# An encoder block on one core: the k chunk is loaded and split earlier, the norm row is made between k blocks, and constant products stand before the first gathered rows

**Profile.** One profiled execution on the slowest core, in us unless ns is written; L12 is line 12 of the kernel. 1 busy time (PEld: TensorE's weight loads), 2 busy tenths in 40 slices (PEclk: granted clock), 3 DMA queues, 4 the chain that ended last, 5 costly groups with the idle time before them and its releaser, 6 DMA issues.

```text
span 1479.4 us, 21548 instructions
## 1 busy us (share of the span) xinstructions
PE 1446.2 (98%) x8416; PEld 733.1 (50%) x8416; DVE 597.9 (40%) x1034; ACT 322.9 (22%) x467; POOL 90.2 (6%) x194
## 2 busy tenths in 40 slices
PE   7999999999999999999999999999999999999997
PEld 6878778987684333333333333333333333333333
DVE  4234565535345443233432334323333332334326
ACT  6054677423240111011110101101011010011103
POOL 0011110000001010000000000000000000000000
PEclk9999999999999999999999999999999999999999
DMA  9011142433248999999999999999999999999995
GB/s 345 6 58 58 58 171 87 170 98 134 115 181 330 332 401 404 408 393 409 403 407 409 401 412 401 407 403 409 409 402 409 408 408 410 401 409 409 409 415 223
DMA packets 96395, 463.14 MB, mean 313 GB/s; under 512 B 8354, under 2 KB 8387, under 8 KB 63587
## 3 DMA queue, kind: packets, MB, share of 16 engines
q1 hardware_dynamic: 91426, 451.92, 77.0%
q0 software_dynamic: 3328, 9.44, 2.3%
q10 hardware_dynamic: 1600, 1.21, 0.3%
HBM read 456.26 MB, written 7.34 MB: 313 GB/s over the span
## 4 chain that ended last, share of the span: by engine, by line
PE 82%; DMA 13%; SPq 2%; DVE 2%; issue 1%; ACT 1%; DVEq 0%; POOLq 0%; ACTq 0%
PE psum L1143 24%; PE psum L670 18%; DMA ring<-in_w_gu 13%; PE psum L1212 12%; PE psum L1151 8%; PE psum L1113 4%; PE psum L1221 3%; PE psum L891 2%; PE psum L849 2%; SPq L594 1%; PE psum L710 1%; PE psum L1195 1%; PE psum L1104 1%; PE psum L977 1%; PE psum L998 1%
## 5 line engine op out<-in xcount | busy, mean ns | idle before, releaser
L1143 PE MATMUL psum<-ring,MIX 128*64 128x512 f32 x2048 | 460.5, 598 | 7.1 <-DMA ring<-in_w_gu 6.5
L1143 PEld LDWEIGHTS psum<-ring,MIX 128*64 128x64 f32 x2048 | 141.0, 137 | 295.4 <-issue 289.8
L2326 DVE TENSOR_TENSOR X<-X,psum 128x1024 f32<-128x1024 f32 x60 | 73.3, 1221 | 263.5 <-PE psum L1113 245.3
L670 PE MATMUL psum<-ring_split,H_hi 128*128 128x512 f32 (+1 forms) x448 | 132.4, 380 | 2.0 <-DVE MIX_lo L1716 1.7
L1212 PE MATMUL psum<-ring,RGb 128*64 128x512 f32 x512 | 120.0, 601 | 0.0
L1151 PE MATMUL psum<-ring,MIX 128*32 128x512 f32 x1024 | 119.4, 597 | 0.0
L1212 PE MATMUL psum<-ring,A 128*64 128x512 f32 x512 | 117.6, 599 | 0.3 <-DVE X L2326 0.3
L1643 ACT ACTIVATE y_hi<-psum,KDb 64x512 fp32r<-64x512 f32 x62 | 42.3, 682 | 296.4 <-PE psum L1212 296.0
L2313 DVE TENSOR_SCALAR H<-psum,KDb 16x256 f32<-16x256 f32 x64 | 30.6, 478 | 161.9 <-PE psum L1212 161.2
L670 PEld LDWEIGHTS psum<-ring_split,H_hi 128*128 128x128 f32 x448 | 81.9, 190 | 18.0 <-issue 2.5
L1705 DVE TENSOR_TENSOR ring_split<-ring,ring_split 128x2048 fp32r<-128x2048 f32 x30 | 67.4, 2287 | 40.3 <-ACT ring_split L1366 40.1
(11 more groups left out here) (347 smaller groups left out, 1668.5 us busy)
## 6 DMA issues: line engine op xcount, KB each, us to landing
ring<-in_w_gu SPq DMA_DIRECT2D x128, 2048.0 KB, 21.9
ring<-in_w_down SPq DMA_DIRECT2D x128, 1024.0 KB, 21.4
ring<-in_w_in SPq DMA_DIRECT2D x5, 2048.0 KB, 9.0
ring<-in_w_out SPq DMA_DIRECT2D x2, 2048.0 KB, 7.7
ring<-in_w_mk SPq DMA_DIRECT2D x2, 2048.0 KB, 7.9
ring<-in_w_mv SPq DMA_DIRECT2D x2, 2048.0 KB, 8.0
ring<-in_w_mq SPq DMA_DIRECT2D x2, 2048.0 KB, 7.8
ring<-in_w_mo SPq DMA_DIRECT2D x2, 2048.0 KB, 8.5
```

The costliest lines, as they stand in the source:

```text
L670: ins = mm(dst, lhsT=lhs(a, k), rhs=rhs(b, k), start=n == 0 and j == 0, stop=n == KT - 1 and j == 2)
L1143: last = mm(psum[h:h + CS, SET[b][u], :], lhsT=xs[b][:, k, 0:CS], rhs=gu_w(c)[:, k2, a:a + 512], start=k == 0, stop=k == KT - 1)
L2326: v.tensor_tensor(X[:, i, :], X[:, i, :], psum[:, 6:8, :].rearrange("p a b -> p (a b)"), ALU.add)\
```

**Old kernel.**

| | before |
|---|---|
| median of 3 runs | 1479.72 us |
| profiled execution, its own time | 1481.09 us |
| its span in the trace | 1479.4 us |
| PE (TensorE matmul) busy | 1446.2 us, 98% |
| DVE (VectorE) busy | 597.9 us, 40% |
| ACT (ScalarE) busy | 322.9 us, 22% |
| HBM traffic | 313 GB/s over the span |
| chain that ended last | PE 82%, DMA 13% |

**Computes.**

```
h = rmsnorm(x, g_mix)                       # x: 512 x 1024
proj = h @ w_in                             # qs, ks, vs: 512 columns each
o_sb = stick_breaking_group(qs, ks, vs)     # 8 heads
... gated linear attention, w_out, memory attention ...
x = x + moe_ffn(rmsnorm(x, g_ffn), ...)     # top 4 of 32 experts
y = rmsnorm(x, g_final)
```

**Change tried.** The k chunk is loaded in two halves ahead of the x rows, the first half with a semaphore of its own. ScalarE splits k before it squares the x rows; VectorE splits it before it copies the norm row. TensorE makes the norm row after the first two k blocks, in the bank of the fourth, and holds the fourth k block until VectorE has copied it. Bank `R` goes from the plan of banks, so that each later block's place in its pool of banks moves by one. Before the wait for the first gathered rows, `keep_clock(5)` issues five products of constants into bank 2.

```
 def plan_banks():
     plan = Banks()
-    plan.add(("R",), "dve")
...
         def wait_chunk(eng, name, u):
-            wait_slot(eng, *SPLITS[name][0:2])
+            if (name, u) == ("k", 0):
+                eng.wait_ge(s_khalf, 16)
+            else:
+                wait_slot(eng, *SPLITS[name][0:2])
...
-            for i in range(TT):
-                sp.dma_start(x_first[:, i, :], x[0, i * P:(i + 1) * P, :]).then_inc(s_x[i], 16)
             for n, (s, src, after) in enumerate(LOADS):
...
+                if n == 1:
+                    for u in range(2):
+                        ks = slice(4 * u, 4 * u + 4)
+                        sp.dma_start(slot(s)[:, ks, :], src[:, ks, :]).then_inc(s_w[s] if u else s_khalf, 16)
+                    for i in range(TT):
+                        sp.dma_start(x_first[:, i, :], x[0, i * P:(i + 1) * P, :]).then_inc(s_x[i], 16)
+                    continue
...
-                if part == 3:
-                    pe.wait_ge(s_const, 1)
-                    pe.wait_ge(s_r0, 1)
-                    b = begin(("R",))
-                    for i in range(TT):
-                        last = mm(b[:, i * P:(i + 1) * P], lhsT=rstd[:, i:i + 1].broadcast_to([P, P]),
-                                  rhs=ident[:, :], start=True, stop=True)
-                    done(last)
...
+            def rstd_rows():
+                pe.wait_ge(s_const, 1)
+                pe.wait_ge(s_r0, 1)
+                for i in range(TT):
+                    last = mm(bank(("ks", 3))[:, i * P:(i + 1) * P], lhsT=rstd[:, i:i + 1].broadcast_to([P, P]),
+                              rhs=ident[:, :], start=True, stop=True)
+                last.then_inc(s_rfill, 1)
+
             for j in range(4):
                 wait_split("k")
+                if j == 2:
+                    rstd_rows()
+                if j == 3:
+                    pe.wait_ge(s_rrow, 1)
                 b = begin(("ks", j))
                 done(contract_split(b, chunk_cols("k", j * P, P), all_rows))
...
             pe.wait_ge(s_first, 1)
+            keep_clock(5)
             pe.wait_ge(s_xrow, 16)
             x_transpose(0, 0, True)
...
+            split_chunk_hi("k")
             act.wait_ge(s_eps, 1)
             for i in range(TT):
                 act.wait_ge(s_x[i], 16)
                 ch.inc(go(x_first[:, i, :], x_first[:, i, :], ACT.Square, accum_out=ssq[:, i:i + 1]))
             ch.wait()
             power_half(rstd[:, 0:TT], ssq[:, 0:TT], D).then_inc(s_r0, 1)
-            split_chunk_hi("k")
...
-            wait_filled(dve, ("R",))
-            took(("R",), v.tensor_copy(rstd_row, bank(("R",))))
-            dve.wait_ge(s_dve_took, n_took[0])
+            split_chunk_lo("k")
+            dve.wait_ge(s_rfill, 1)
+            v.tensor_copy(rstd_row, bank(("ks", 3))).then_inc(s_rrow, 1)
+            dve.wait_ge(s_rrow, 1)
             dve.wait_ge(s_r0, 1)
...
             for j in range(4):
                 by_token(("qs", j), qsT[:, j, :], 0.125)
-            split_chunk_lo("k")
```

More of the change, by code:

```diff
@@ L356, in build @@
         s_q = [sem(f"q_quarter_loaded_{q}") for q in range(3)]
+        s_khalf = sem("first_half_of_k_chunk_loaded")
+        s_rfill = sem("rstd_rows_multiplied")
+        s_rrow = sem("rstd_row_ready")
         s_qhi = sem("even_q_quarter_hi_ready")
```

**After the run.** The edit saved 0.67% of the run time.

| | before | after |
|---|---|---|
| median | 1479.70 us (4 runs, 1477.71 to 1479.88) | 1469.24 us (4 runs, 1468.13 to 1470.72) |
| profiled execution, its own time | 1481.09 us | 1469.91 us |
| its span in the trace | 1479.4 us | 1467.2 us |
| PE (TensorE matmul) busy | 1446.2 us | 1440.7 us |
| chain that ended last | PE 82%, DMA 13% | PE 85%, DMA 12% |

The kernel is faster by 10.5 us: ratio 0.9933, 95% interval 0.9916 to 0.9950, which is 7.4 to 12.4 us. The profiled executions are one of each kernel; their own times differ by 11.2 us and their spans by 12.2 us.

What follows compares the result with a forecast made beforehand. The prediction took TensorE, busy for 98% of the span, to set the end; 1479.7 us less 7.9 at the k blocks and 0.5 at the gather gave 1471.3 us, range 1468.6 to 1474.5.

Steps and rivals of the forecast that it cites:

- The 7.9 us at the start: Start of the k blocks: TensorE's 5.9 us wait and 2.0 us of low clock behind it go.
- this lead goes through: From the k blocks to the items: TensorE has nearly no gaps, so all later work moves up too.
- The way to a slower kernel: Items' weight loads fall out of step, waits grow from 7 to about 20 us, ending at 1484 us; slower 0.03.
- k is loaded ahead of the x rows: Start: k lands some 5.4 us earlier, near 21 us, and its split ends near 25 us, before the q products end.
- The norm row only moves: Norm row's matmuls: two k blocks run before them; rstd ready near 28 us, over 10 us early.
- The constant products ahead of the gather: Gather: five products fill 1.37 us idle, cost at most 0.1 us; 0.5 us counted of 1.7 us low clock.

**Why the prediction was right, and what it had wrong.**

The prediction said 1471.3 us (1468.6 to 1474.5), 8.4 us less than before, and the kernel takes 1469.24 us, 10.5 us less. The main cause of the gain is that k is split at once on ScalarE and VectorE, ahead of the square sums, the norm row and the q blocks. TensorE waited 5.94 us for the lo part of k and then worked at half clock for some microseconds; now it goes from the q products into k at 29.67 us without a wait and at full clock, and the v blocks end 8.12 us earlier.

1. *The 7.9 us at the start, as 5.9 us of wait and 2.0 us of low clock: right.* The v blocks ended at 82.42 us and now end at 74.30. The granted clock from 37 to 46 us went from 0.78 to 1.00. The claim that this lead goes through held: it is 8.14 us at the block that starts at 139.23 us in the kernel before. The way to a slower kernel that the prediction named, weight loads of the items that fall out of step, did not come: TensorE waited 6.1 us for them behind the gather, against 6.5 before.

2. *The reason it gave for it, that k is loaded ahead of the x rows: only half right.* The prediction put the gain down to k landing 5.4 us earlier (6.25 by the traces, from when ScalarE could go on with the last of k: 26.28 against 20.03 us) and let both engines be free for it. With the load order alone the kernel took 1480.07 us (ratio 1.0004, interval 0.9995 to 1.0013) and TensorE waited 5.95 us as before: k was in memory, but its hi parts stood behind the squares until 28.16 us and its lo parts behind the q blocks until 32.70 us. With the old load order and all else changed (k still in two halves) it took 1470.87 us and TensorE waited 0.86 us. So the order of the two engines' work is what the gain needs; the load order is worth about 1.1 us on top of it, by the ends of the v blocks (75.37 against 74.30 us), and nothing without it. What the two halves alone bring was not run. The Trainium skill (TensorE: Matmul & The Clock Gate, in the section on the array's 16 parts) has ScalarE's and VectorE's queues as strict first in, first out; the traces agree, as VectorE left k's finished hi half alone and took the norm row and four q blocks first.

3. *The norm row only moves: right.* It costs 0.89 us between the k blocks. With the row back between the q products the v blocks ended 0.32 us later, and the kernel took 1470.07 us.

4. *The constant products ahead of the gather: the term was mis-sized.* The prediction saw 1.7 us of low clock there and counted 0.5, as it could not say whether the products would hold the clock. They do: the first 16 gate and linear products took 5.31 us before and take 3.65 now. Without the constant products low clock came back (1.64 us lost); with them alone, in the kernel before, the 16 products took 3.65 us too. All five traces with them stay at full clock there, all three without them fall to 0.50. In the timed runs this is hard to see: taking the products out of the changed kernel put the median up by 1.4 us, with runs that overlap, and putting them into the kernel before brought it down by 0.7 us, with an interval that holds zero. The items behind it take up to a microsecond more or less from trace to trace, so only the trace shows the effect clearly.

5. *What the prediction did not see: 1.65 us near 140 us.* The kernel before has another stretch of low clock there, behind sixteen products only two columns wide. It is gone in the changed kernel, though nothing there was changed. With 8.16 us of warm products put in ahead of k, so that this work came at its old time, the clock fell again, to 0.54 and 0.61 from 140 to 144 us. So in the traces this gain goes with the hour at which the work comes and with nothing that was changed there, and the next change that moves the start by some microseconds may give it back. What ties the clock to the hour stays open, and with one trace of each kernel it is not shown that the low clock comes in every execution. That the forecast without this term was still near is luck of a kind: it had room in the range, not a place in the sum.

Together the traces give 8.1 + 1.65 + 1.7 = 11.4 us, and some 0.7 us more in the items make 12.2 us between the two spans. The same two executions differ by 11.2 us in their own times, which also hold what lies outside the span, and the medians give 10.5 us, with an interval from 7.4 to 12.4. Runs of the kernel before spread from 1475.7 to 1480.9 us, so what lies between these sums was not settled.

**What to carry to other kernels.**

When a product waits for a prepared operand, follow that operand through every engine that touches it and ask what stands ahead of it in each program: an earlier load is worth nothing while the engine that must split it is bound to other work first. Add to an idle gap of TensorE the low clock behind it (5.9 us of waiting cost 8.1 here), and judge a filler of a gap by the clock and the length of the products behind it in the trace, as one or two microseconds vanish in the spread of the times. Be wary of a gain at a place that was not changed: move the work back in time with harmless products and see whether it goes.

**What the runs showed of the hardware that was not expected.**

The same work lost the clock in four traces and kept it in four, and of all that was varied only the time at which it arrives sorts them. Near 140 us, TensorE was busy for 5.90 of the 6 us before, in the kernel that fell to 0.50 and in the one that did not. In the four traces in which this work came at its old time (the kernel before, the load order alone, the constant products alone, the added warm products) the clock fell; in the four in which it came 7 to 8 us earlier it stayed at 1.00.

The Trainium skill (TensorE: Matmul & The Clock Gate, "What's actually happening") says that the monitor behind the clock runs freely and doesn't reset when a kernel starts, so that the place of a change depends on how the work lies to it. That the padded run lost the clock agrees, as its added products moved the work in time and left it as it was. By that sentence a low clock should also come and go between executions of one kernel, and the records point that way. The 28 products of constants that open every kernel are the same, yet their length differs from trace to trace; first the kernel before, then the changed one:

```profile
1.10 6.08 PE L681 MATMUL psum<-ones 128*128 128x128 f32 x28 [1.10 <-POOL ones L2436]
1.10 4.83 PE L691 MATMUL psum<-ones 128*128 128x128 f32 x28 [1.10 <-POOL ones L2452]
```

That points to a clock whose course is not fixed to the program's start. These lengths don't sort the traces either: they are 5.56 to 6.21 us in the four that fell near 140 us and 4.83 to 5.96 in the four that did not. The mean granted clock of a whole run also differs between runs of one kernel, from 0.993 to 0.996 in the kernel before and from 0.995 to 0.998 without the constant products, where 1.65 of 1479 us is 0.001; that mean also counts the idle end of a run, where a low clock costs nothing (0.55 from 1474 us on in the trace before). In the kernel before, the seven runs at 0.993 took 1479.8 us on average and the nine at 0.995 took 1478.0. Which stretches of low clock came and went in them is not on record, so four of four against none of four is what eight executions showed, and not a rule.

A fall of the clock does not need a long gap ahead of it: at the gather the clock fell behind 1.37 us of idling that followed products 32 columns wide. At the start it stayed at 1.00 behind 0.86 us that followed dense q products, in the run with the x rows loaded first.
